# Row buffers in one turning order, the fourth row block loaded at chunk 13, and re-laid first chunks of pass 0, in a decoder layer kernel on 8 cores

## The chip, the cores and the metric

The kernel runs on the 8 cores of one Trainium2 chip, the same program on each. The metric is device time in microseconds, of the slowest core. In the texts TensorE is PE, VectorE DVE, ScalarE ACT, GpSimd POOL and SyncE SP, as the profile writes them. SP here does nothing but wait and issue transfers.

## What is computed

One layer of a hybrid decoder, for 4096 prompt rows per core and 16 sample rows per core, with a width of 1024 and a feed-forward width of 2816:

```python
def decoder_layer(x, lp, mk, mv, conv_buf, h0, swa_cache):
    B, T, _ = x.shape
    x = x + 0.5 * rms_norm(swiglu(rms_norm(x, lp['ln_ffn1_pre']), lp['w_ffn1_in'], lp['w_ffn1_out']), lp['ln_ffn1_post'])
    xn = rms_norm(x, lp['ln_mix_pre'])
    q_swa, k_swa, v_swa, q_mem, x_rnn, g_rnn = jnp.split(xn @ lp['w_in'], IN_SPLITS, axis=-1)
    ...
    o = jnp.concatenate([o_swa, o_mem, o_rnn], axis=-1) @ lp['w_out']
    x = x + rms_norm(o, lp['ln_mix_post'])
    x = x + 0.5 * rms_norm(swiglu(rms_norm(x, lp['ln_ffn2_pre']), lp['w_ffn2_in'], lp['w_ffn2_out']), lp['ln_ffn2_post'])
    return x, nk, nv, new_conv, h_last

def swiglu(x, w_in, w_out):
    gate, up = jnp.split(x @ w_in, 2, axis=-1)
    return (jax.nn.silu(gate) * up) @ w_out
```

Between the feed-forward parts lie sliding-window attention with sinks, attention over 256 memory rows, and a gated linear recurrence.

## The kernel before

The prompt is cut into 8 tiles of 512 rows, tile 8 (SMP) is the 16 sample rows. There are 15 passes over feed-forward weights: pass 0 does the first feed-forward part of tiles 0 and 1 and the sample rows, passes 1 to 6 that of tiles 2 to 7, passes 7 to 14 the second part of tiles 0 to 7. A pass has 22 chunks of 128 hidden columns. The points of the program are (pass, "g", tile, chunk), 8 gate matmuls, (pass, "u", tile, chunk), 8 up matmuls, and then (pass, "o", s, q), the output matmuls of row block s (128 rows) in six parts. In pass 0 the two tiles share the weights: `chunk_order` lets tile 1 follow tile 0 by LAG = 6 chunks, so chunks 0 to 6 of tile 0 come first, then one chunk of tile 1 and one of tile 0 in turns.

`plan` writes down, for each point, the events that every engine carries out behind its matmuls: "load" and "store" (SP moves a row block of 128 x 1024 between memory and a row buffer `xsb`), "sq" (ACT squares a block with its row sums; POOL makes 1/sqrt from them in two steps, `rstd`), "xn" (ACT scales the block into bf16), "tr" (PE transposes it in 8 matmuls, DVE evicts it with the gain, `evict`), "res" and "add" (DVE, block of the way out). PRE_LOAD, PRE_SQ and PRE_XN give the chunks at which the next pass's four blocks are loaded, squared and scaled. The mixing part (attention, recurrence) is spread as small events ("op", "P", "U", "S") over passes 1 to 13; its own rows have the buffers 3 to 6. Each engine goes through the points in order and waits on semaphores, so what stands behind a waiting instruction on its engine stands too.

Row buffers: the four blocks of the way in have buffers 0, 1, 2, 2, and those of the way out take them by their number modulo 3 (modulo 4 in pass 0), from 0. `load_x` on SP waits until the buffer's earlier user is done: for a block of the way in that is its "xn", for one of the way out that its store has landed.

Weights: 17 pieces of 1 MB (bf16) a pass, 11 for gate and up (two chunks each), 6 for the output, in a ring of 7. In pass 0 POOL loads them from the f32 weights with a cast (`load_piece`), SP stores each as bf16 (`keep_piece`, at KEEP_AT), and later passes load the stored ones on SP. Piece n + 7 waits until the last user of piece n is done, and until piece n is stored. ACT issues few transfers.

At the start SP asks for the four blocks of tile 0, POOL for pieces 0 and 1 when block 3 has landed; ACT computes two small constants, then squares and scales the four blocks; PE transposes them through the one bank psT; SP asks for tile 1's four blocks and the sample rows when piece 0 has landed; they are squared and scaled at chunks 1 to 5 of tile 0.

## Time and profile before

| | |
|---|---|
| 3 runs | median 2395.7 us, lowest 2391.98 us, highest 2575.5 us |
| the profiled execution | 2390.48 us, its span on the slowest core (5) 2388.9 us |
| spans of the cores | 2368.2 to 2388.9 us |
| PE busy | 2328.5 us (97%) in 13594 matmuls |
| DVE, ACT, POOL busy | 1219.1 us, 1012.9 us, 198.5 us |
| granted PE clock | 0.994 to 0.997 by core |
| moved by DMA | 512.19 MB, 214 GB/s |
| chain that ended last | PE 89%, DMA 6%, ACT 2% |

How to read it: PE is busy almost throughout, so the time is its matmuls plus the stretches in which it waits or in which its clock is lower. The other engines are busy half of the time or less; they matter where PE waits for them. A busy share of an engine tells nothing of that; the waits of PE and the chain that ended last do.

### The profile page before, as it was taken

To read this page: it belongs to the slowest core of one execution; us is meant where nothing else is said; L and a number is where in the kernel's file an instruction comes from. 1 tells how busy PE (TensorE), PEld (TensorE's weight loads), DVE (VectorE), ACT (ScalarE), POOL (GpSimd) and SP (SyncE) were. 2 spreads that over 40 slices of the span, in tenths; PEclk is the share of its full clock that TensorE was granted. 3 is DMA by queue.
4 is the path that set the end of the run, shared out by engine and by line. 5 is a ranking of instruction groups with operands and counts; after the bars stand their busy time and mean duration, and the time that the engine had idled before them with its cause. 6 is when DMAs were issued, how large, how long until landed. Compare 5 with 4: busy or idle time off the path is not lost.

```text
span 2388.9 us, 39945 instructions; the slowest of 8 cores (2368.2 to 2388.9 us)
## 1 busy us (share of the span) xinstructions
PE 2328.5 (97%) x13594; PEld 1152.5 (48%) x13594; DVE 1219.1 (51%) x2395; ACT 1012.9 (42%) x2141; POOL 198.5 (8%) x475
## 2 busy tenths in 40 slices
PE   6999999999999999999999999999899999999998
PEld 2665444444444444444444444444344444444584
DVE  3343447445753755475467547553335753754333
ACT  4131236534652753465256337433235732743111
POOL 2011100010010001001000100010000010000000
PEclk9999999999999999999999999999999999999999
DMA  8989876894877859768786563696856566557552
GB/s 172 228 195 231 271 227 197 247 266 151 255 243 216 239 161 269 251 192 229 229 234 226 200 250 141 222 252 188 270 187 207 198 213 229 204 166 254 185 190 90
DMA packets 94743, 512.19 MB, mean 214 GB/s; under 512 B 14176, under 2 KB 14592, under 8 KB 53776
## 3 DMA queue, kind: packets, MB, share of 16 engines
q1 hardware_dynamic: 81584, 427.14, 52.0%
q0 software_dynamic: 7632, 47.32, 13.3%
q10 hardware_dynamic: 5328, 35.17, 4.6%
q8 instruction: 114, 1.87, 0.3%
q14 instruction: 85, 0.70, 0.1%
HBM read 483.61 MB, written 93.20 MB: 241 GB/s over the span
## 4 chain that ended last, share of the span: by engine, by line
PE 89%; DMA 6%; ACT 2%; issue 1%; DVE 1%; POOL 0%; SPq 0%; ACTq 0%; DVEq 0%; POOLq 0%
PE ps L739 41%; PE ps L781 19%; PE ps L890 6%; PE ps L730 6%; PE ps L769 5%; PE ps L865 4%; PE psT L704 2%; PE psT L924 2%; DMA arena<-x_mid 1%; DMA x_mid<-xsb 1%; DMA ring<-w_ff 1%; DMA xsb<-x_prompt 1%; PE ps L939 1%; PE ps L907 1%; PE ps L886 1%
## 5 line engine op out<-in xcount | busy, mean ns | idle before, releaser
L739 PE MATMUL ps<-xF,ring 128*128 128x512 bf16 x4928 | 1130.1, 382 | 1.8 <-DVE xF L1411 1.6
L739 PEld LDWEIGHTS ps<-xF,ring 128*128 128x128 bf16 x4928 | 471.0, 98 | 557.5 <-issue 34.8
L781 PE MATMUL ps<-ring,gT 128*128 128x512 bf16 x2068 | 473.4, 380 | 5.0 <-DMA ring<-scr_ff 2.8
L1482 DVE SCALAR_TENSOR_TENSOR tb<-tb,ps 128x512 f32<-128x512 f32 (+1 forms) x352 | 241.9, 687 | 451.7 <-ACT tb L1182 367.6
L1182 ACT ACTIVATE tb<-ps 128x512 f32<-128x512 f32 x308 | 183.8, 597 | 433.4 <-PE ps L739 422.6
L1486 DVE TENSOR_TENSOR gT<-tb,ps 128x512 bf16<-128x512 f32 (+1 forms) x330 | 227.4, 689 | 171.2 <-PE ps L739 140.8
L781 PEld LDWEIGHTS ps<-ring,gT 128*128 128x128 bf16 x2068 | 196.3, 98 | 233.0 <-issue 16.2
L1158 ACT ACTIVATE junk<-ps 128x1024 bf16<-128x1024 f32 (+1 forms) x96 | 98.1, 1022 | 302.5 <-PE ps L781 196.4
L1249 ACT ACTIVATE arena<-ps,ust 128x256 bf16<-128x256 f32 (+1 forms) x384 | 177.0, 471 | 68.1 <-DVE ust L1533 41.6
L1772 POOL TENSOR_SCALAR stat<-stat 128x1 f32<-128x1 f32 (+1 forms) x199 | 47.4, 238 | 1801.9 <-ACT junk L1158 924.7
L890 PE MATMUL ps<-xM,wmix 128*128 128x512 bf16 x704 | 166.3, 379 | 1.3 <-DVE arena L1447 1.3
L1447 DVE SCALAR_TENSOR_TENSOR tb<-ps,stat,gpost 128x1024 f32<-128x1024 f32 x50 | 64.2, 1283 | 166.6 <-POOL stat L1775 166.5
L769 PE MATMUL ps<-ring,gT 128*128 128x512 bf16 x572 | 130.9, 379 | 0.0
L1533 DVE CUSTOM_DVE_ANT_0 ps<-ps,mask,sinkn 128x256 f32<-128x256 f32 (+1 forms) x256 | 107.9, 484 | 35.6 <-PE ps L907 35.6
L1411 DVE TENSOR_TENSOR xF<-psT,cs 128x1024 bf16<-128x1024 bf16 (+1 forms) x61 | 73.6, 1206 | 93.3 <-PE psT L704 93.2
L865 PE MATMUL ps<-wmix,arena 128*128 128x512 bf16 (+1 forms) x528 | 119.3, 379 | 0.3 <-DVE arena L1447 0.3
L1775 POOL TENSOR_TENSOR stat<-stat,neg_half 128x1 f32<-128x1 f32 (+1 forms) x199 | 114.8, 577 | 29.6 <-POOL stat L1772 0.4
L1271 ACT ACTIVATE arena<-psT 128x1024 bf16<-128x1024 bf16 (+1 forms) x96 | 97.8, 1018 | 44.0 <-PE psT L924 44.0
L1133 ACT ACTIVATE xnb<-xsb,stat 128x1024 bf16<-128x1024 f32 (+1 forms) x85 | 97.1, 1142 | 39.9 <-POOL stat L1775 26.1
L1123 ACT ACTIVATE junk<-xsb 128x1024 bf16<-128x1024 f32 (+1 forms) x85 | 89.5, 1052 | 52.7 <-DMA xsb<-x_mid 47.2
L890 PEld LDWEIGHTS ps<-xM,wmix 128*128 128x128 bf16 x704 | 68.5, 98 | 82.7 <-issue 1.8
L704 PE MATMUL psT<-ident,xnb 128*128 128x128 bf16 (+1 forms) x808 | 63.6, 223 | 38.3 <-ACT xnb L1133 33.0
(205 smaller groups left out, 1848.9 us busy)
## 6 DMA issues: line engine op xcount, KB each, us to landing
ring<-scr_ff SPq DMA_DIRECT2D x238, 1024.0 KB, 8.5
xsb<-x_mid SPq DMA_DIRECT2D x96, 512.0 KB, 6.2
xsb<-x_prompt SPq DMA_DIRECT2D x64, 512.0 KB, 10.4
x_mid<-xsb SPq DMA_DIRECT2D x48, 512.0 KB, 8.0
ring<-w_ff POOLq DMA_DIRECT2D x17, 1024.0 KB, 13.9
scr_ff<-ring SPq DMA_DIRECT2D x17, 1024.0 KB, 14.5
scr_ff<-w_ff POOLq DMA_DIRECT2D x17, 1024.0 KB, 13.6
arena<-x_mid SPq DMA_DIRECT2D x32, 512.0 KB, 7.9
```

The lines of the kernel that those rows point to most:

```text
L704: m = pe.transpose(out=psT[:, kc * 128:kc * 128 + pn], in_=xnbuf(job)[0:pn, kc * 128:(kc + 1) * 128], identity=ident[0:pn, 0:pn])
L730: m = pe.matmul(ps[:, k + h, 0:HW], lhsT=w[:, kc, c0:c0 + 128], rhs=x[:, kc, h * HW:(h + 1) * HW], start=kc == 0, stop=kc == 7)
L739: m = pe.matmul(ps[:, k, :], lhsT=w[:, kc, c0:c0 + 128], rhs=x[:, kc, 0:NT], start=kc == 0, stop=kc == 7)
L769: m = pe.matmul(ps[0:pn, pk + h, :], lhsT=lt, rhs=out_piece(n)[:, fc % 4, h * 512:(h + 1) * 512], start=fc == 0, stop=fc == NFC - 1)
L781: m = pe.matmul(ps[0:pn, pk + half, :], lhsT=lt, rhs=out_piece(n)[:, fc % 4, half * 512:(half + 1) * 512], start=fc == 0, stop=fc == NFC - 1)
L865: m = pe.matmul(ps[0:pn, SB[half], :], lhsT=lt, rhs=wmix[:, c0:c0 + 512], start=ch == 0, stop=ch == 7)
L890: m = pe.matmul(ps[:, b, :], lhsT=w[:, kc, c0:c0 + 128], rhs=xM[:, kc, :], start=kc == 0, stop=kc == 7)
L1182: i = act.activation(out=tb[:, k, 0:NT], in_=ps[:, bank, :], func=AF.Tanh, scale=0.5)
L1249: i = act.activation(out=Pb[:, u % 2, c, c0:256], in_=sc, func=AF.Exp, scale=-1.0 if kind == "swa" else 1.0, bias=st[:, 0, c:c + 1], accum ...
L1482: i = dve.scalar_tensor_tensor(out=t, in0=t, scalar=1.0, in1=gate, op0=ALU.add, op1=ALU.mult)
L1486: i = dve.tensor_tensor(out=out, in0=t, in1=up, op=ALU.mult)
L1775: i = pool.tensor_tensor(out=r[0:pn], in0=v[0:pn], in1=neg_half[0:pn], op=ALU.pow)
```

## The change

1. Row buffers. `row_slot` gives the blocks of later passes, way in and way out alike, buffers 0 to 2 in the order in which they are loaded: four in, four out, four in, and so on. In pass 0 the way out starts with buffer 1 of 4, and the fourth block of the way in has buffer 0.
2. The fourth block is loaded at chunk 13, not 16, and squared at chunk 17, not 20.
3. Pass 0: LAG is 4, and in a turn the chunk of tile 1 comes ahead of that of tile 0. The sample rows are asked for right behind tile 0's, tile 1's behind the first gate chunk of tile 0 rather than behind piece 0. Tile 1's blocks are squared at chunks 1 and 2 and scaled at chunks 2 and 3; the transposes stand at chunk 3.
4. At the start DVE squares blocks 1 and 3 of tile 0, and 2 and 3 of tile 1 (`sq_dve`; the squares themselves go to columns of gT0 that are not in use yet). Both tiles' blocks are transposed into four banks (psT, 4, 5, 6), not one. ACT's constants move behind the rows, with a small exp ahead of them.
5. POOL issues piece 0 when block 1 has landed, piece 1 behind two rstd steps, piece 2 when block 1 of tile 1 has landed.

The core of the diff:

```diff
-LAG = 6
+LAG = 4
+FIRST_SQ_AT = [("g", 0, 1), ("g", 0, 2), ("u", 0, 2), ("u", 0, 2)]
+FIRST_XN_AT = [("u", 0, 2), ("g", 0, 3), ("u", 0, 3), ("u", 0, 3)]
+FIRST_TR_AT = [("g", 0, 3), ("u", 0, 3), ("u", 0, 3), ("u", 0, 3)]
...
     for x in range(NFC + lag):
+        if x >= lag:
+            out.append((1, x - lag))
         if x < NFC:
             out.append((0, x))
-        if x >= lag:
-            out.append((1, x - lag))
...
-PRE_LOAD = (4, 6, 8, 16)
-PRE_SQ = (10, 12, 14, 20)
+PRE_LOAD = (4, 6, 8, 13)
+PRE_SQ = (10, 12, 14, 17)
...
-    start_jobs = [("pre", 0, 0, s) for s in range(4)] + [("pre", 0, 1, s) for s in range(4)] + [("pre", 0, SMP, 0)]
+    start_jobs = [("pre", 0, 0, s) for s in range(4)] + [("pre", 0, SMP, 0)] + [("pre", 0, 1, s) for s in range(4)]
...
+    def row_slot(p, job):
+
+        if p == 0:
+            return job[3] % 3 if job[0] == "pre" else (1 + out_subs(0).index((job[2], job[3]))) % 4
+        turn[0] += 1
+        return (turn[0] + 1) % 3
...
-                elif job[0] == "pre":
-                    xs_order.append((job, 4 if job[2] == SMP else min(job[3], 2)))
+                elif job[0] == "pre" and job[2] == SMP:
+                    xs_order.append((job, 4))
                 else:
-                    xs_order.append((job, out_subs(PTS[n][0]).index((job[2], job[3])) % (4 if PTS[n][0] == 0 else 3)))
+                    xs_order.append((job, row_slot(PTS[n][0], job)))
...
+    SQ_DVE = [start_jobs[1], start_jobs[3], start_jobs[7], start_jobs[8]]
+    TR_BANK = {("pre", 0, ti, s): (TBK, 4, 5, 6)[s] for ti in range(2) for s in range(4)}
...
-        for i in range(5):
-            if i < 4:
-                sq(start_jobs[i])
-            if i:
-                xn(start_jobs[i - 1])
...
+        def sq_dve(job):
+
+            k = SQ_DVE.index(job)
+            x_in[xs_of[job]].wait_ge(dve, job)
+            if k:
+                ss_dve.wait_ge(dve, SQ_DVE[k - 1])
+            i = dve.tensor_tensor_reduce(out=gT0[:, NFC - 2:NFC, 0:NT], in0=halves(xs(job)), in1=halves(xs(job)), scale=1.0 / 1024,
+                                         scalar=0.0, op0=ALU.mult, op1=ALU.add, accum_out=st3(job)[0])
+            ss_dve.then_inc(i, job)
...
         rstd(start_jobs[0])
-        x_in[3].wait_ge(pool, start_jobs[3])
+        x_in[1].wait_ge(pool, start_jobs[1])
         load_piece(0)
+        for job in start_jobs[1:3]:
+            rstd(job)
         load_piece(1)
-        for job in start_jobs[1:4]:
-            rstd(job)
+        rstd(start_jobs[3])
+        rstd(start_jobs[4])
...
             if p == 0 and kind == "g" and a == 0:
-                if b == 0:
-                    ring_sig(0).wait_ge(pool, 0)
+                if b == 2:
+                    x_in[xs_of[start_jobs[6]]].wait_ge(pool, start_jobs[6])
                     load_piece(2)
-                elif b == 2:
-                    ring_sig(1).wait_ge(pool, 1)
+                elif b == 3:
                     load_piece(3)
...
         for i, job in enumerate(start_jobs):
-            if i == 4:
-                ring_sig(0).wait_ge(sp, 0)
+            if i == 5:
+                gate_mm.wait_ge(sp, (0, 0, 0))
             load_x(job)
```

In the program of TensorE, the first transposes and matmuls before (psT is the one transpose bank, xF the transposed rows of tile 0, ring the weight pieces):

```order
L704 MATMUL psT<-ident,xnb 128x128 [waits xn_done,xnT_done]
L704 MATMUL psT<-ident,xnb 128x128 x7
L739 MATMUL ps<-xF,ring 128x512 [waits xnT_done,ring_cast0]
L739 MATMUL ps<-xF,ring 128x512 x31
L739 MATMUL ps<-xF,ring 128x512 [waits ring_cast1,gate_done]
```

and now:

```order
L728 MATMUL ps<-ident,xnb 128x128 [waits xn_done]
L728 MATMUL ps<-ident,xnb 128x128 x7
L763 MATMUL ps<-xF,ring 128x512 [waits xnT_done,ring_cast0]
L763 MATMUL ps<-xF,ring 128x512 x15
L728 MATMUL psT<-ident,xnb 128x16 [waits xn_done]
```

A transpose no longer waits for the eviction of the one before it (xnT_done), and the sample rows are transposed behind chunk 0.

In the program of DVE, from the start to tile 1's evictions, now (L1452 is the square, a reduce with its sum; L1443 an eviction, L1524 and L1528 the two products of a chunk; arena holds tile 1's transposed rows):

```order
L1452 ISA gT,stat<-xsb 128x2x512 [waits x_in3,ss_dve]
L1452 ISA stat 128x1
L1443 TENSOR_TENSOR arena<-psT,cs 128x8x128 [waits tr_mm]
L1524 SCALAR_TENSOR_TENSOR tb<-tb,ps 128x512 [waits tanh_done]
L1528 TENSOR_TENSOR gT<-tb,ps 128x512 [waits gate_done,up_mm]
L1443 TENSOR_TENSOR arena<-ps,cs 128x8x128 [waits tr_mm] x3
L1524 SCALAR_TENSOR_TENSOR tb<-tb,ps 128x528 [waits tanh_done]
```

Before, DVE had no squares, and one eviction stood behind each chunk's products; now three stand together behind those of chunk 3.

In the program of POOL, the weight pieces before, in the order 4, 5, 6, 7, 8 with the rstd steps of tile 1's last block and the sample rows between them (ring_cast2 says that piece 2 has landed, up_mm that TensorE is done with a chunk, scr0_0 that piece 0 is stored):

```order
L1784 DMA ring<-w_ff0 128x4096 [waits ring_cast2]
L1772 TENSOR_SCALAR stat<-stat 128x1 [waits ss_done]
L1775 TENSOR_TENSOR stat<-stat,neg_half 128x1 [waits v_done]
L1784 DMA ring<-w_ff0 128x4096 [waits ring_cast3]
L1772 TENSOR_SCALAR stat<-stat 16x1 [waits ss_done]
L1775 TENSOR_TENSOR stat<-stat,neg_half 16x1 [waits v_done]
L1784 DMA ring<-w_ff0 128x4096 [waits ring_cast4]
L1784 DMA ring<-w_ff0 128x4096 [waits up_mm,scr0_0]
L1784 DMA ring<-w_ff0 128x4096 [waits up_mm,scr0_1]
```

and now, pieces 3, 4, 7, 5, 6 and 8:

```order
L1830 DMA ring<-w_ff0 128x4096
L1830 DMA ring<-w_ff0 128x4096 [waits ring_cast2]
L1830 DMA ring<-w_ff0 128x4096 [waits up_mm,scr0_0]
L1830 DMA ring<-w_ff0 128x4096 [waits ring_cast3]
L1830 DMA ring<-w_ff0 128x4096 [waits ring_cast4]
L1830 DMA ring<-w_ff0 128x4096 [waits up_mm,scr0_1]
```

Piece 7, which waits for a chunk of tile 1 and for a store, has moved ahead of pieces 5 and 6.

## Rows read from the trace of the kernel before

**Rows 1.** The page: busy us (share of the span) x instructions.
```profile
PE 2328.5 (97%) x13594; PEld 1152.5 (48%) x13594; DVE 1219.1 (51%) x2395; ACT 1012.9 (42%) x2141; POOL 198.5 (8%) x475
```
**Rows 2.** Waits of PE over the span: us in total, times, longest.
```profile
PE psT L704 <- ACT xnb L1133: 33.0, 7, 12.3
```
**Rows 3.** PE in order of time: start, us, what [idle before <-releaser].
```profile
12.34 1.01 PE L704 MATMUL psT<-ident,xnb 128*128 128x128 bf16 x8 [12.34 <-ACT xnb L1133]
...
23.50 13.29 PE L739 MATMUL ps<-xF,ring 128*128 128x512 bf16 x48 [1.58 <-DVE xF L1411]
40.53 1.01 PE L704 MATMUL psT<-ident,xnb 128*128 128x128 bf16 x8 [3.73 <-ACT xnb L1133]
41.33 6.03 PE L739 MATMUL ps<-xF,ring 128*128 128x512 bf16 x16
...
60.42 3.76 PE L730 MATMUL ps<-arena,ring 128*128 128x264 bf16 x32 [1.07 <-DVE arena L1411]
64.01 2.32 PE L739 MATMUL ps<-xF,ring 128*128 128x512 bf16 x10
...
476.46 1.01 PE L704 MATMUL psT<-ident,xnb 128*128 128x128 bf16 x8 [2.42 <-ACT xnb L1133]
...
1723.00 1.01 PE L704 MATMUL psT<-ident,xnb 128*128 128x128 bf16 x8 [8.95 <-ACT xnb L1133]
```
**Rows 4.** Two stretches: us, busy of each engine, PEclk, DMA share, GB/s.
```profile
25.50:27.50 2.00, 2.00 (x6) 0.73 (x5) 0.00 (x0) 0.34 (x1) 0.00 (x0) 1.00 1.00 143
...
42.50:44.50 2.00, 2.00 (x6) 0.73 (x5) 1.15 (x2) 1.01 (x1) 0.51 (x1) 0.50 1.02 164
```
**Rows 5.** Chain that ended last, first 60 us: start, us, what.
```profile
2.44 9.07 DMA xsb<-x_prompt
...
12.12 10.99 DMA ring<-w_ff
...
23.18 13.51 DMA xsb<-x_prompt
```
**Rows 6.** DMA issues from 1 to 1.2 us: KB each, us to landing.
```profile
xsb<-x_prompt SPq DMA_DIRECT2D x1, 512.0 KB, 5.7
```
**Rows 7.** The other engines in order of time, first 20 us.
```profile
8.71 1.04 ACT L1123 ACTIVATE junk<-xsb 128x1024 bf16<-128x1024 f32 x1
...
10.02 0.22 POOL L1772 TENSOR_SCALAR stat<-stat 128x1 f32<-128x1 f32 x1 [7.94 <-ACT junk L1123]
...
11.04 1.15 ACT L1133 ACTIVATE xnb<-xsb,stat 128x1024 bf16<-128x1024 f32 x1
...
13.46 1.23 DVE L1411 TENSOR_TENSOR xF<-psT,cs 128x1024 bf16<-128x1024 bf16 x1 [4.31 <-PE psT L704]
```
**Rows 8.** Two lines of the kernel: duration ns min/median/max, first and last start.
```profile
L1775 POOL TENSOR_TENSOR stat<-stat,neg_half x199: 557/567/1445, 10.4 to 2378.1; 128x1 f32<-128x1 f32 x193, 16x1 f32<-16x1 f32 x6
...
L1467 DVE TENSOR_TENSOR xsb<-xsb,tb x51: 1214/1219/1227, 214.2 to 2380.2; 128x1024 f32<-128x1024 f32 x50, 16x1024 f32<-16x1024 f32 x1
```
**Rows 9.** DMA issues of the first 70 us, the sample rows (issued at 25.33 us).
```profile
xsb<-x_sample SPq DMA_DIRECT2D x1, 64.0 KB, 17.7
```
**Rows 10.** The page's costliest groups: xcount | busy us, mean ns | idle before.
```profile
L1482 DVE SCALAR_TENSOR_TENSOR tb<-tb,ps 128x512 f32<-128x512 f32 (+1 forms) x352 | 241.9, 687 | 451.7 <-ACT tb L1182 367.6
```
**Rows 11.** DMA issues from 48.5 to 49 us, the store of piece 0.
```profile
scr_ff<-ring SPq DMA_DIRECT2D x1, 1024.0 KB, 16.2
```
**Rows 12.** Waits of SP over the span: us in total, times, longest us.
```profile
SPq L73 <- DMA x_mid<-xsb: 135.9, 25, 13.4
...
SPq L73 <- DMA y_prompt<-xsb: 61.4, 15, 18.1
```
**Rows 13.** Chain from 440 to 480 us: start, us, what.
```profile
441.70 11.42 DMA x_mid<-xsb
...
453.60 18.99 DMA arena<-x_mid
```
**Rows 14.** DMA share in tenths, 1665 to 1725 us in 40 slices.
```profile
DMA  4999999999999999999999999998899999999714
```

More of the change, by code:

```diff
@@ L247, in plan @@
                     put((p, "g", x, PRE_XN[s]), "xn", job)
-    for i in range(5):
-        job = ("pre", 0, 1, i) if i < 4 else ("pre", 0, SMP, 0)
-        put((0, "g", 0, (1, 2, 3, 4, 5)[i]), "sq", job)
-        put((0, "u", 0, (1, 2, 3, 4, 5)[i]), "xn", job)
-        put((0, "u", 0, (2, 3, 4, 5, 6)[i]), "tr", job)
+    put((0, "u", 0, 0), "tr", ("pre", 0, SMP, 0))
+    for i in range(4):
+        job = ("pre", 0, 1, i)
+        put((0,) + FIRST_SQ_AT[i], "sq", job)
+        put((0,) + FIRST_XN_AT[i], "xn", job)
+        put((0,) + FIRST_TR_AT[i], "tr", job)
     for k in range(9):
@@ L453, in emit @@
     ss_done = sig("ss_done")
+    ss_dve = sig("ss_dve")
+    table_in = sig("table_in")
     v_done = sig("v_done")
@@ L628, in emit @@
     held_tmp = {}
-    job_list = list(start_jobs[:4])
+    job_list = list(start_jobs[:5])
     for evs in AT:
@@ L653, in emit, with turned @@
             held_tmp[side] = job
+    SQ_DVE = [start_jobs[1], start_jobs[3], start_jobs[7], start_jobs[8]]
+    TR_BANK = {("pre", 0, ti, s): (TBK, 4, 5, 6)[s] for ti in range(2) for s in range(4)}
+    def turned(job):
+        k = TR_BANK.get(job, TBK)
+        return psT[:] if k == TBK else ps[:, k, :].bitcast(BF16)
     def st3(job):
@@ L701, in tr @@
             xn_done.wait_ge(pe, job)
-            bk.take(pe, TBK, (xnT_done, job))
+            bk.take(pe, TR_BANK.get(job, TBK), (xnT_done, job))
+            dst = turned(job)
             for kc in range(8):
-                m = pe.transpose(out=psT[:, kc * 128:kc * 128 + pn], in_=xnbuf(job)[0:pn, kc * 128:(kc + 1) * 128],
+                m = pe.transpose(out=dst[:, kc * 128:kc * 128 + pn], in_=xnbuf(job)[0:pn, kc * 128:(kc + 1) * 128],
                                  identity=ident[0:pn, 0:pn])
@@ L815, in carrying_bank @@
                 return (4, 2, 0)[(2 * fc + (kind == "u")) % 3]
-            alone = fc - (NFC - LAG)
+            alone = fc - (NFC - LAG) - 1
             if alone < 0:
@@ L1118, in sq @@
         def sq(job):
+            if job in SQ_DVE:
+                return
             _, g, ti, s = job
@@ L1359, in act_program @@
         c_in[2].then_inc(act.dma_start(out=sinkb[:], in_=sinks.partition_broadcast(128)), "sinks", 16)
+        lam = cs[:, rgv_c + 6:rgv_c + 8]
+        set_up.wait_ge(act, "half")
+        i = act.activation(out=rgc[:, 6, 0:1], in_=neg_half[:], func=AF.Exp)
+        table_in.then_inc(i, "exp")
+        sq(start_jobs[0])
+        xn(start_jobs[0])
+        sq(start_jobs[2])
+        for i in (1, 2, 3):
+            xn(start_jobs[i])
+        sq(start_jobs[4])
+        xn(start_jobs[4])
         c_in[1].wait_ge(act, "cs")
-        lam = cs[:, rgv_c + 6:rgv_c + 8]
+        table_in.wait_ge(act, "exp")
         i = act.activation(out=rgc[:, 6, :], in_=lam, func=AF.Exp, scale=-1.0)
@@ L1366, in act_program @@
         set_act.then_inc(i, "ln")
-        for i in range(5):
-            if i < 4:
-                sq(start_jobs[i])
-            if i:
-                xn(start_jobs[i - 1])
         set_up.wait_ge(act, "all")
@@ L1721, in sample @@
                     s_dve.then_inc(i, ("om", pm))
+        sq_dve(start_jobs[1])
+        sq_dve(start_jobs[3])
+        for job in start_jobs[:4]:
+            evict(job)
         c_in[1].wait_ge(dve, "cs")
@@ L1729, in dve_program @@
         set_dve.then_inc(i, "rgc")
-        for job in start_jobs[:4]:
-            evict(job)
         c_in[2].wait_ge(dve, "sinks")
@@ L1741, in dve_program @@
                     evict(ev[1])
+                elif ev[0] == "sq" and ev[1] in SQ_DVE:
+                    sq_dve(ev[1])
                 elif ev[0] == "sqp" and ev[1][2] == SMP:
@@ L1827, in sample @@
                 mb_in[mb(g)].then_inc(pool.dma_start(out=MB[mb(g)], in_=mem_vp[g + 2]), ("v", g + 2), 16)
-        pool.memset(neg_half[:], -0.5)
+        set_up.then_inc(pool.memset(neg_half[:], -0.5), "half")
         i = pool.memset(tb[:, 0, :], 1.0)
```

5 lines of the change are left out of this document (3 added, 2 removed).

## The prediction

> **What bounds the kernel now.** I began with TensorE's busy time on core 5, the slowest: 2328.5 us, 97% of the span of 2388.9 us [rows 1]. So TensorE sets the end, and a change that leaves its matmuls as they are, as this one does, can win or lose only in the 60 us in which it isn't busy, and in the stretches where its clock is down.
>
> Where those 60 us lie is in the waits of TensorE [rows 2]: 33.0 us of them on normalised rows from ScalarE, in 7 waits, 12.3 us the longest. The order in time of its work [rows 3] places them. 12.34 us pass before the first transpose, transposes with gaps follow up to 23.50 us, and 3.73 us are idle ahead of 40.53 us; tile 1 begins at 60.42 us. Much later 2.42 us are idle ahead of 476.46 us and 8.95 us ahead of 1723.00 us. The windows [rows 4] add what an idle stretch costs afterwards: behind the 3.73 us the granted clock is 0.50 (the level of 1.2 GHz). In matmuls: the one at 41.33 us ran 16 in 6.03 us, the one at 64.01 us 10 in 2.32 us; 16 at full clock would be 3.7 us, so the restart cost some 2.5 us (I take 0.43 us for each slow one and 0.216 us for each quick one, 13 of them slow: 2.8 us). The first 48 matmuls took 13.29 us [rows 3], again 2.9 us over 48 x 0.216, though the window from 25.5 us shows no lower clock [rows 4]. The chain that ended last in the first 60 us [rows 5] names three transfers: rows of tile 0 (9.07 us), weight piece 0 (10.99 us, from 12.12 us), rows of tile 1 (13.51 us, from 23.18 us).
>
> **The start, up to the first matmul.** Piece 0 was issued only when all four row blocks had landed, at 12.12 us, and landed at 23.11 us; the last eviction ended at about 23.3 us. Two chains end together, so either alone gives nothing, and the change shortens both. Piece 0 now waits for row block 1 and stands behind the first rstd on POOL. The first block landed at 1.06 + 5.7 = 6.8 us [rows 6], the fourth at 11.5 us [rows 5], so the second at about 8.4 us. From the square of a block to POOL's first step go 10.02 - 8.71 = 1.3 us, the two steps take 0.22 us [rows 7] and 0.57 us [rows 8], with hand-overs of 0.2 us: 9.1 us. Plus 10.99 us: 20.1 us. The other chain: the normalising of block 1 no longer stands behind a second square on ScalarE, VectorE squares blocks 1 and 3, and the four transposes go to four banks, so none waits for an eviction. ScalarE squares block 0 until 8.0 us, normalises it from 9.1 us, squares block 2 until 11.5 us and normalises three more, 1.15 us each [rows 7]: 15.2 us with the hand-overs; VectorE's four evictions (1.23 us each, [rows 7]) start when its second square is over, at 12.8 us, and end at 17.7 us. The square on VectorE is not in the trace. Bounds: 1.04 us, ScalarE's square [rows 7], and two plain adds of two SBUF tensors of that size, 2.44 us [rows 8]. I take 1.3 us, as one pass with a sum behind it is nearest to the one add of 1.22 us; at 2.44 us the evictions end at 18.9 us, still before piece 0. So piece 0 decides, and the first matmul comes at 20.3 us instead of 23.50 us: 3.2 us.
>
> GpSimd's own steps beside a VectorE instruction that reads two SBUF tensors are a case that the start of the old kernel doesn't have. The slowest of 199 pow steps took 1.445 us against a median of 0.567 us [rows 8]; if that were such a meeting, one rstd and the issue behind it come 0.9 us later, and the gain of the start falls to 2.3 us. The Trainium skill (GPSIMD Engine Reference, Key points) speaks against this change here: GpSimd shares its SBUF interfaces with VectorE and contends with instructions of two SBUF inputs, which both new squares are. By the row's median nothing is lost; by that rule the sum below would come out 0.9 us higher, at 2389 us. I take none, as little more than the first rstd's 0.8 us lies beside the first square (from 8.4 us).
>
> **Tile 1.** Its rows are asked for after the first gate chunk, at 20.3 + 8 x 0.43 = 23.7 us, no sooner in time than before (23.18 us), but LAG 4 needs them after 4 chunks of tile 0, not 7. What helps is that piece 2 isn't issued until block 1 of tile 1 has landed, where before it was issued with the rows. Bounds for the last block: 10.5 us from the first request as at the start (1.06 to 11.51 us, [rows 5]), so 34.2 us, and as before, where the sample row at the end of that queue landed at 25.3 + 17.7 = 43.0 us [rows 9], 19.8 us after the first request, so 43.5 us. Only piece 1 shares the engines and ends about 28 us, so I take 35 us. Then the rows hide. TensorE's 4 chunks with the transposes end at 20.3 + 13 x 0.43 + 51 x 0.216 + 0.8 = 37.7 us. VectorE is late next: product of up 2 until 34.5 us, two squares until 37.2, eviction of block 0 until 38.4, the two products of chunk 3 (0.69 us each, [rows 10]) until 39.8, three evictions until 43.5 us. TensorE waits from about 40.1 us; tile 1 begins at 43.6 us. An idle stretch of 3.5 us is as long as the 3.73 us one, so I charge 2.8 us for the restart. Now both kernels at one point: before, tile 1 began at 60.42 us with 7 chunks of tile 0 done; now with 4, and 3 chunks are 48 x 0.216 = 10.4 us. 43.6 + 2.8 + 10.4 = 56.8 us against 60.42 us: **3.6 us gained**. Bounds: 6.4 us if the clock stays up in the wait; a loss of 1 us if the rows land as late as 43 us (square, rstd, normalising, transpose, eviction behind them take 5 us: 48.4 + 2.8 + 10.4 = 61.6 us).
>
> **The rest of pass 0.** The same matmuls, in another order. GpSimd's queue isn't the same: piece 7 (which waits for chunk 1 of tile 1 and for the store of piece 0) now stands ahead of pieces 5 and 6. It is held by the store. A piece alone lands in 11.0 us [rows 5], and takes 7.3 us of all engines (1.05 MB at 143 GB/s with a DMA share of 1.00, [rows 4]). Piece 2 is issued at some 32 us, when block 1 is there, and lands near 43 us, piece 3 near 50 us. The store of piece 0 waits for piece 3. It took 16.2 us [rows 11], so 66 us at most, about 62 us as fewer pieces share the engines. Piece 5 follows 0.6 us later and lands 11.0 + 7.3 = 18 us later, up to 25 us with stores and rows beside it: 80 to 91 us. TensorE wants it for chunk 10 of tile 0 at 46.4 + 6 x 7.05 + 3.6 = 92.3 us (a pair of chunks is 64.01 - 60.42 + 3.45 us). So 1 to 12 us of slack cover it, and I charge nothing. If the cover goes, TensorE waits and its clock falls.
>
> **Later passes: the turning row buffers.** Before, the first row load of a pass (chunk 4) took the buffer whose store had been issued 5 points earlier, and SP, which is served in order, stood until the store had landed; everything behind it stood too. SP waited 135.9 us for x_mid stores and 61.4 us for y_prompt stores, 18.1 us the longest [rows 12]. In the new order that load takes a buffer stored two blocks earlier. How much reaches TensorE? Of its waits only two stand behind such a stall. Ahead of 476.46 us: a store of 11.42 us ended at 453.12 us, the mixing part's load behind it was issued at 453.60 us and took 18.99 us [rows 13]. It could go 3.8 us sooner, more than the 2.42 us idle. But the queue ahead of it wasn't empty, so an earlier issue may wait in the queue instead: half of 2.42 + 2.8 us, 2.6 us, less for cores without that gap; I take 1 us. Ahead of 1723.00 us (8.95 us idle): SP stood behind a y_prompt store, its longest wait of 18.1 us. But the third row load stands at chunk 8, ahead of the load that TensorE waits for, and by the new order it takes that very store's buffer. The wait moves there, and the DMA engines are busy at eight or nine tenths through almost the whole stretch [rows 14]: I take 0. The fourth block's load at chunk 13 ends SP's wait for ScalarE at chunk 16, where no wait of TensorE stands: 0.
>
> **Sum.** 3.6 + 1 = 4.6 us off the profiled execution, whose own time is 2390.5 us: 2386 us. The median of the runs, 2395.7 us, is 5 us above that and the lowest, 2391.98 us, 1.5 us, so I add 2 us: **2388 us**. About 2%, 48 us, is what a measurement of this kernel can tell from no change.
>
> **Rivals.** (a) The start gains, the later passes too: the gap at 1723 us closes because SP is no longer held at chunk 4, so its queue is emptier at chunk 8. For it: those 18.1 us. Against: the saturated DMA and the wait at chunk 8. It gives 8.95 + 2.8 us more: about 2376 us. (b) Tile 1's rows land as late as before, since piece 1 holds the engines: no gain at the start, 2393 us. (c) Slower: piece 5 lands after 92 us, because piece 7 stands ahead of it and waits for a store. It decides from a store that lands later than 66 us or from pieces more than 12 us apart. The price is the lateness plus 2.8 us: 8 us late gives 10.8 - 4.6 = 6 us above, 2399 us. (d) The shifted buffers do nothing at all and the start's 3.6 us vanish in the row and weight waits behind pass 0: 2393 us, as (b). The DMA-bound gap at 1723 us is the place where such a gain could be given back.
>
> **How the numbers follow.** Forecast 0.52 (own range 2381 to 2394), (a) 0.16, (b) with (d) 0.18, (c) 0.14. The range reaches from (a), less 2 us, to (c): 2374 to 2401 us. A change by 48 us would need something that no row holds; each side gets 0.01.
>
> **What would show it.** Right: first matmul near 20.3 us, piece 0 issued near 9 us; tile 1's first matmul near 43.6 us after some 3.5 us idle, with a granted clock of 0.5 behind it; no SP wait for a store ahead of the loads at chunk 4; a wait of 7 to 9 us near 1719 us. Wrong: a wait of TensorE on a weight piece between 85 and 110 us; a square on VectorE above 2 us; the gap at 1723 us gone.

## The result and the profile after

| | before | after |
|---|---|---|
| runs | 20, median 2392.82 us | 20, median 2391.38 us, lowest 2384.58 us |
| ratio of undisturbed runs | | 0.9982 [0.9973, 0.9990], 4.3 us faster |
| the profiled execution | 2390.48 us | 2384.99 us |
| spans of the cores | 2368.2 to 2388.9 us | 2365.2 to 2383.5 us |

Many runs of the changed kernel fell in the chip's slower state, so its median says little and the ratio, of undisturbed runs alone, is what counts. Forecast were 2388 us and a gain of 4.6 us, far within 2%; the measured 4.3 us is as small. The slowest core is now 7; I compare core 5 with the rows of before, which are of core 5, wherever times of one core matter.

The busy line of the page (core 7), which answers to [rows 1]:

```profile
PE 2325.9 (98%) x13594; PEld 1152.2 (48%) x13594; DVE 1223.5 (51%) x2403; ACT 1009.6 (42%) x2134; POOL 200.6 (8%) x475
```

The matmuls are the same in number; DVE has the four squares more. The longest waits of TensorE on core 5 now, as in [rows 2] (us in total, times, longest):

```profile
PE psT L728 <- ACT xnb L1159: 22.7, 4, 10.1
PE ps L728 <- ACT xnb L1159: 4.6, 5, 1.7
PE ps L763 <- DMA ring<-w_ff: 3.3, 1, 3.3
...
PE ps L805 <- DMA ring<-scr_ff: 3.1, 1, 3.1
PE ps L754 <- DVE arena L1443: 2.5, 1, 2.5
```

The wait on scaled rows has shrunk from 33.0 us to 27.3 us (22.7 and 4.6), and the waits on single evictions at the start are gone from this core. A wait on weight piece 0 at the start is new, and the one on VectorE's evictions of tile 1, 1.07 us before [rows 3], is 2.5 us. TensorE of core 5 in order of time, as in [rows 3] (start, us, what, idle before and releaser):

```profile
10.06 1.01 PE L728 MATMUL psT<-ident,xnb 128*128 128x128 bf16 x8 [10.06 <-ACT xnb L1159]
...
20.36 5.95 PE L763 MATMUL ps<-xF,ring 128*128 128x512 bf16 x16 [3.29 <-DMA ring<-w_ff]
...
39.16 0.61 PE L728 MATMUL ps<-ident,xnb 128*128 128x128 bf16 x8 [1.20 <-ACT xnb L1159]
40.20 0.61 PE L728 MATMUL ps<-ident,xnb 128*128 128x128 bf16 x8 [0.43 <-ACT xnb L1159]
43.27 6.55 PE L754 MATMUL ps<-arena,ring 128*128 128x264 bf16 x32 [2.47 <-DVE arena L1443]
```

Behind the idle time the clock is down, as in [rows 4] (stretch; us, busy of PE, PEld, DVE, ACT, POOL; PEclk, DMA share, GB/s): the 32 matmuls took 6.55 us where the same 32 take 3.76 us later on, 2.8 us more.

```profile
44.00:46.00 2.00, 2.00 (x11) 1.34 (x10) 0.00 (x0) 0.00 (x0) 0.00 (x0) 0.50 1.00 160
46.00:48.00 2.00, 2.00 (x11) 1.34 (x10) 0.19 (x1) 0.61 (x1) 0.00 (x0) 0.50 1.05 168
```

The chain that ended last on core 5, first 60 us, as in [rows 5]: rows, square, rstd, then piece 0 and TensorE; only then VectorE's squares and evictions.

```profile
1.07 5.27 DMA xsb<-x_prompt
...
8.11 0.48 POOL stat L1821
8.59 0.56 issue
9.15 11.08 DMA ring<-w_ff
20.23 0.14 issue
20.36 5.95 PE ps L763 x16
...
34.33 1.22 DVE gT L1452
```

The waits of SP for stores (core 7), as in [rows 12]:

```profile
SPq L76 <- DMA x_mid<-xsb: 122.1, 20, 13.4
...
SPq L76 <- DMA y_prompt<-xsb: 26.5, 11, 5.2
```

SP's longest y_prompt wait fell from 18.1 us to 5.2 us. TensorE gained nothing by it. "The late gap" is from here on the idle time of TensorE around the wait ahead of 1723.00 us in [rows 3]. The chain of core 7 near it now:

```profile
1675.13 25.23 DMA y_prompt<-xsb
...
1700.42 0.32 SPq L1988
...
1700.79 13.48 DMA xsb<-x_mid
```

A y_prompt store takes 25.23 us, SP issues the row loads when it has landed, and TensorE's transpose comes at 1718.34 us on this core after 9.30 us idle.

How long SP was held there matters for what follows. Before, it waited 13.2 to 18.4 us for that store on every core. Now it waits 2.9 to 3.2 us on cores 0, 3, 5 and 7, and not at all on cores 1, 2, 4 and 6; yet TensorE is idle on those four too, for 5.65 to 8.85 us. On core 2 SP goes straight from a weight load to the row load (SP's issues, then the chain):

```profile
1679.16 0.32 SPq L2011 DMA_DIRECT2D ring<-scr_ff  x1
1679.57 1.05 SPq L1988 DMA_DIRECT2D xsb<-x_mid  x2
```

```profile
1680.00 16.13 DMA xsb<-x_mid
```

Counted back from the moment at which TensorE ran out of work, the load started 8.3 us ahead before and 9.8 us ahead now (means of eight cores), and took 12.8 us and 14.1 us. So 1.5 us of earlier issue went nearly whole into a slower transfer, and the gap stayed.

**A measure for all that follows.** The slowest core isn't the same one in each execution. So I read three points of TensorE's order of work on all eight cores and took the mean: the first matmul with weights, the first output matmul of pass 0, and the transposes of the mixing part near 277 us that follow a 2 us wait on "DVE xM". A fourth number is the idle time of TensorE from 1685 to 1740 us. "Points" is the gain at 277 us plus the gain in the late gap, against before; the last column is the ratio of runs, taken of 2392 us.

| kernel | first matmul | first output matmul | near 277 us | late gap | points, us | ratio [interval] | us |
|---|---|---|---|---|---|---|---|
| before | 23.23 | 196.14 | 280.90 | 8.71 | | | |
| after | 19.65 | 192.30 | 276.33 | 8.40 | 4.9 | 0.9982 [0.9973, 0.9990] | 4.3 |
| e1 | 19.30 | 191.79 | 275.71 | 8.63 | 5.3 | 0.9983 [0.9971, 0.9996] | 4.1 |
| e2 | 23.37 | 195.94 | 280.39 | 8.12 | 1.1 | 0.9988 [0.9978, 0.9997] | 2.9 |
| e3 | 19.29 | 188.42 | 272.34 | 8.36 | 8.9 | 0.9955 [0.9942, 0.9968] | 10.8 |
| e4 | 19.69 | 192.49 | 276.40 | 2.27 | 10.9 | 0.9953 [0.9936, 0.9969] | 11.2 |
| e5 | 19.13 | 189.20 | 273.12 | 2.29 | 14.2 | 0.9941 [0.9925, 0.9956] | 14.1 |
| e6 | 19.16 | 189.06 | 273.06 | 1.53 | 15.0 | 0.9939 [0.9926, 0.9952] | 14.6 |
| e7 | 19.26 | 191.00 | 275.22 | 8.58 | 5.8 | 0.9980 [0.9969, 0.9991] | 4.8 |
| e8 | 21.90 | 194.51 | 278.78 | 8.65 | 2.2 | 0.9997 [0.9987, 1.0008] | 0.7 |
| e9 | 19.17 | 189.29 | 273.49 | 2.14 | 14.0 | 0.9938 [0.9922, 0.9954] | 14.8 |
| e10 | 19.64 | 191.41 | 275.48 | 2.31 | 11.8 | 0.9947 [0.9931, 0.9963] | 12.7 |
| e11 | 19.33 | 192.37 | 276.29 | 8.82 | 4.5 | 0.9982 [0.9973, 0.9992] | 4.3 |
| e12 | 21.90 | 194.31 | 279.65 | 8.41 | 1.6 | 0.9986 [0.9976, 0.9996] | 3.3 |

In every row the points stand within 2 us of the ratio, which itself is open by 2 to 4 us either way. So two places, pass 0 and the late gap, hold nearly all of what these kernels differ by. A difference of under 1 us between two rows means nothing: e3 and e5 are the same kernel up to some 1600 us and differ by 0.8 us at 277 us. Each row is one profiled execution.

### The profile page after: what moved, and what is told of

Same layout as the page of the kernel before. It is cut to its first block, busy times and chain, and to the rows that moved or that the text cites. A ratio compares the mean times of both kernels' runs of the same rounds, so it can differ in the third digit from the quotient of the medians.

```text
span 2383.5 us, 39972 instructions; the slowest of 8 cores (2365.2 to 2383.5 us)
## 1 busy us (share of the span) xinstructions
PE 2325.9 (98%) x13594; PEld 1152.2 (48%) x13594; DVE 1223.5 (51%) x2403; ACT 1009.6 (42%) x2134; POOL 200.6 (8%) x475
## 4 chain that ended last, share of the span: by engine, by line
PE 88%; DMA 6%; ACT 2%; issue 2%; DVE 1%; POOL 0%; ACTq 0%; SPq 0%; DVEq 0%; POOLq 0%
PE ps L763 40%; PE ps L805 19%; PE ps L754 7%; PE ps L914 6%; PE ps L793 4%; PE ps L889 4%; DMA xsb<-x_mid 3%; PE psT L948 2%; PE psT L728 2%; DMA y_prompt<-xsb 1%; PE ps L963 1%; PE ps L931 1%; PE ps L910 1%; DMA arena<-mem_vp 1%; DMA ring<-scr_ff 1%
## 5 line engine op out<-in xcount | busy, mean ns | idle before, releaser
L1524 DVE SCALAR_TENSOR_TENSOR tb<-tb,ps 128x512 f32<-128x512 f32 (+1 forms) x352 | 241.8, 687 | 439.7 <-ACT tb L1208 359.0
L1528 DVE TENSOR_TENSOR gT<-tb,ps 128x512 bf16<-128x512 f32 (+1 forms) x330 | 227.5, 689 | 171.0 <-PE ps L763 139.8
L1443 DVE TENSOR_TENSOR xF<-psT,cs 128x1024 bf16<-128x1024 bf16 (+1 forms) x58 | 69.9, 1205 | 82.2 <-PE psT L728 82.2
L1606 DVE TENSOR_SCALAR arena<-arena,ust 128x256 bf16<-128x256 bf16 (+1 forms) x384 | 83.8, 281 | 10.4
```

Source lines behind the costliest of these rows:

```text
L1524: i = dve.scalar_tensor_tensor(out=t, in0=t, scalar=1.0, in1=gate, op0=ALU.add, op1=ALU.mult)
L1528: i = dve.tensor_tensor(out=out, in0=t, in1=up, op=ALU.mult)
```

## The experiments

**e1, the changed kernel without the turning buffers** (slots as before, fourth block at chunk 16), and **e2, the kernel before with them alone**.

```diff
-PRE_LOAD = (4, 6, 8, 13)
-PRE_SQ = (10, 12, 14, 17)
+PRE_LOAD = (4, 6, 8, 16)
+PRE_SQ = (10, 12, 14, 20)
...
-                elif job[0] == "pre" and job[2] == SMP:
-                    xs_order.append((job, 4))
+                elif job[0] == "pre":
+                    xs_order.append((job, 4 if job[2] == SMP else min(job[3], 2)))
                 else:
-                    xs_order.append((job, row_slot(PTS[n][0], job)))
+                    xs_order.append((job, out_subs(PTS[n][0]).index((job[2], job[3])) % (4 if PTS[n][0] == 0 else 3)))
```

e2 makes the opposite edit on the kernel before.

> The changed kernel with the old row buffers and the fourth block's load and square back at chunks 16 and 20; the start of pass 0 stays new. Theory 1 (the start gives nearly all): the wait of TensorE before the transpose at about 278 us ends as early as in the changed kernel (mean over cores 276.3 us, before 280.9 us), the ratio to the kernel before is 0.998 to 0.999. Theory 2 (the turning buffers give it): the ratio is 1.000 and the milestone at 278 us is that of the changed kernel, but it is given back between 300 and 1700 us. In both, SP stands again behind a y_prompt store ahead of the load at chunk 4, 15 to 20 us at the longest, and the 8 to 10 us wait of TensorE near 1715 us stays.

> The kernel before with the turning row buffers and the fourth block at chunk 13 alone; the start of pass 0 is the old one. Theory 1: ratio 0.9995 to 1.000 (at most 1 us, from the gap near 476 us), the start as before (first matmul at 23 to 24 us, tile 1 at 56 to 60 us), longest SP wait for a y_prompt store down from 18.1 us to some 5 us, and the wait near 1720 us still 7 to 10 us because it moves to chunk 8. Theory 2: ratio 0.998 like the whole change. A third outcome, that the buffers alone cost time, would be a ratio above 1.0005.

Measured: e1 0.9983, e2 0.9988. SP's waits in e1 are those of before (core 6 shown), and the late gap is the same with either set of buffers:

```profile
SPq L76 <- DMA y_prompt<-xsb: 62.2, 15, 19.1
```

At 476 us, where I had put 1 us, the idle time between 300 and 500 us is 1.68 us on the mean of the cores before, 1.11 us after, 1.69 us in e1 and 1.74 us in e2: the two kernels with the turning order stand on either side. SP did what I had counted on there. Behind the x_mid store at 438.14 us it now issues the mixing part's load within 8.38 us (core 5; 11.90 us before, 453.60 - 441.70 us):

```profile
438.14 0.46 SPq L1999 DMA_DIRECT2D x_mid<-xsb  x1
...
446.52 0.92 SPq L1988 DMA_DIRECT2D arena<-x_mid  x2
```

e2's ratio is lower than I expected, and by its interval (0.9978 to 0.9997) e2 is faster than the kernel before; its trace gains 0.5 us at 277 us and 0.6 us in the late gap. But e1, where the same edit is undone, loses nothing, nor does e6 below. The turning order took 35 us of waits for y_prompt stores from SP and gave TensorE at most 1 us or so, which only one of three comparisons shows.

**e3, LAG = 5, and e11, LAG = 6**, each on the changed kernel.

```diff
-LAG = 4
+LAG = 5
```

> The changed kernel with tile 1 five chunks behind tile 0, not four, so one more chunk of tile 0 (3.5 us) runs before tile 1 is needed. If VectorE's chain (squares, products, three evictions in a row) is what TensorE waits for at 40 to 44 us, that chunk fills the idle 2.5 us, tile 1 starts at about 44 us on core 5 with the clock still up, and the whole gains the idle time and the 2.8 us of the slow restart: some 4 to 6 us, ratio to the kernel before 0.996. If it is a transfer that comes with the work of tile 1 (piece 2, asked for at 32 us), TensorE waits for that piece instead and the ratio stays 0.998.

> The changed kernel with LAG = 6, as before the change. Theory 1 (with the new order of transfers tile 1's rows are there at 37 us whatever LAG is; LAG 4 makes TensorE wait for VectorE, LAG 5 and 6 for piece 2 at chunk 4): like e3, 0.9950 to 0.9965, piece 2 waited for 2 to 3 us near 42.5 us. Rival (LAG 4 is what brings the gain, since tile 1's chunks use pieces 0 and 1 again while piece 2 is under way): 0.9985 or above, with longer waits for pieces 2 and 3.

Measured: e3 0.9955, e11 0.9982. With LAG 5 tile 0's chunk 4 stands where TensorE waited for tile 1's evictions. That wait is gone on every core; on four of eight TensorE now waits 0.8 to 2.3 us for piece 2 at that place (core 5):

```profile
38.95 0.61 PE L728 MATMUL ps<-ident,xnb 128*128 128x128 bf16 x8 [1.20 <-ACT xnb L1159]
39.99 0.61 PE L728 MATMUL ps<-ident,xnb 128*128 128x128 bf16 x8 [0.43 <-ACT xnb L1159]
42.85 5.07 PE L763 MATMUL ps<-xF,ring 128*128 128x512 bf16 x16 [2.25 <-DMA ring<-w_ff]
```

The first output matmul comes 3.9 us sooner than with LAG 4, so VectorE's chain at tile 1 was what the changed kernel waited for. I expected the same of LAG 6, and that fell. e11 has the wait for piece 2 too (1.76 us ahead of 43.10 us on core 0), and two more waits that neither LAG 4 nor 5 has:

```profile
52.80 3.76 PE L754 MATMUL ps<-arena,ring 128*128 128x264 bf16 x32 [0.94 <-DVE gT L1528]
...
194.57 3.40 PE L805 MATMUL ps<-ring,gT 128*128 128x512 bf16 x15 [1.07 <-DVE arena L1528]
```

They stand on every core and are 2 us of the 4.0 us by which LAG 6 lies behind LAG 5 at the first output matmul. Both are on products of VectorE, the first where tile 1 starts, the second where its last chunks run alone; why they come with 6 and not with 5 wasn't tried. Of the rest, the wait for piece 2 has 0.6 us: 1.2 us on the mean of the cores, 0.6 us in e3. e11 also says what the shorter lag of the change was worth by itself: nothing, as LAG 6 gives the changed kernel's ratio and its first output matmul (192.37 and 192.30 us).

**e4, the late row load asked for sooner**: on the changed kernel, block 0 of the tile that follows the sample rows is loaded at the sample part's step 10 instead of behind the loads of the step where SP stood.

```diff
     def sec_loads(ev):
         out = []
+        if ev == ("S", 10):
+            out.append(("pre", 1, tile_next(SMP), 0))
...
-                if k == 0 and (prev == SMP or t == SMP):
+                if k == 0 and t == SMP:
...
         def sample(k):
+            for job in sec_loads(("S", k)):
+                load_x(job)
```

> The changed kernel with one load moved: the first row block of tile 6 in the mixing part is asked for by SP at sample step 10 (about 1635 us), not at chunk 8 of pass 10 behind the load that waits for the y_prompt store. Theory 1 (issue order behind a full queue is what makes it late): the 8 to 10 us wait of TensorE near 1715 us goes or shrinks below 2 us, and with the 2.8 us of the slow restart the kernel gains 9 to 12 us against the changed one: ratio to the kernel before 0.994. Rival (the bytes of that stretch set the time): the wait comes back at the next block or at a weight piece within 30 us, and the ratio stays 0.997 to 0.998.

Measured: 0.9953. The late gap falls from 8.40 us to 2.27 us, everything ahead of it stays as it was. Against the changed kernel that is 6.0 us by the points and 6.9 us by the ratio, less than the 9 to 12 us that I expected. SP issues the load at 1622.02 us on core 5, where the changed kernel issued it at 1694.58 us:

```profile
1622.02 0.42 SPq L1990 DMA_DIRECT2D xsb<-x_mid  x1
```

What is left is another wait behind the same store (core 5, the chain, then TensorE's order):

```profile
1678.35 25.33 DMA y_prompt<-xsb
...
1704.63 14.65 DMA xsb<-x_mid
```

```profile
1721.33 3.57 PE L765 MATMUL ps<-xF,ring 128*128 128x512 bf16 x8 [3.08 <-DVE tb L1526]
```

The store still takes 25 us and SP still stands behind it; only TensorE no longer needs what is queued there. That doesn't make the wait the cause of the gap: it held SP for 3.2 us at most, and on four cores not at all. The edit did two things at once. It moved the load more than 70 us ahead in SP's program, and out of the stretch in which the DMA engines were full. These are their windows, e4 behind the new place and the changed kernel behind the old one (core 5; the last three numbers are PEclk, DMA share, GB/s):

```profile
1630.00:1640.00 10.00, 10.00 (x77) 5.01 (x75) 5.54 (x6) 2.15 (x3) 1.41 (x3) 1.00 0.26 65
```

```profile
1690.00:1700.00 10.00, 10.00 (x48) 4.10 (x46) 2.75 (x4) 0.60 (x1) 0.00 (x0) 1.00 1.00 351
```

So the gap could be closed from SP's program, with the same transfers; how much of the 6 us a place just ahead of the held load would give was not run.

**e5, e3 and e4 together, and e6, the same with the old row buffers.**

> Both single edits on the changed kernel: LAG = 5 instead of 4, and the row block whose load stood behind the held chunk 8 load is asked for at sample step 10. Theory 1 (two separate waits of TensorE, one at 40 us behind VectorE, one near 1715 us behind SP's order of issue): the gains add up, 0.9982 - 0.0027 - 0.0029 = 0.9926 of the time before, about 2375 us; no idle above 1.5 us at 43 us and no gap above 4 us near 1715 us on any core. Rival (what bounds the passes behind pass 0 is the DMA traffic, and any gain of the start is given back at row and weight waits): no better than the better of the two, 0.995 or above.

> The kernel of e5 with the row buffers and the fourth block as in the kernel before (0, 1, 2, 2 in and the number modulo 3 out; loaded at chunk 16, squared at 20). Theory 1 (the turning buffers only move a wait of SP, no wait of TensorE hangs on it): within 0.001 of e5, 0.9921 to 0.9936. Rival (the turning order pays once the late load no longer stands behind chunk 8, as the store of a buffer must then have landed sooner): 0.0015 or more above e5, with SP's longest y_prompt wait back at 18 us or more and a gap of TensorE above 4 us near 1715 us.

Measured: e5 0.9941, e6 0.9939. By the points the two gains add up: 4.0 us of LAG 5 (after to e3) and 6.0 us of the row (after to e4) on top of 4.9 us make 14.9 us; e5 has 14.2 us and e6 15.0 us. The ratio of e5 is above the 0.9926 that I expected, with the interval just reaching it, and on cores 0 and 6 TensorE still waits 2.3 us for piece 2, where I expected no idle above 1.5 us. And in e6, with the late load out of its way, the turning order again gains nothing over the old buffers. Both kernels beat the one before and the changed one (0.9982).

**e7, the changed kernel with all squares on ScalarE.**

```diff
-    SQ_DVE = [start_jobs[1], start_jobs[3], start_jobs[7], start_jobs[8]]
+    SQ_DVE = []
...
-        sq(start_jobs[0])
-        xn(start_jobs[0])
-        sq(start_jobs[2])
-        for i in (1, 2, 3):
-            xn(start_jobs[i])
+        for i in range(4):
+            sq(start_jobs[i])
+            if i:
+                xn(start_jobs[i - 1])
+        xn(start_jobs[3])
...
-        sq_dve(start_jobs[1])
-        sq_dve(start_jobs[3])
```

> The changed kernel with all squares of both tiles on ScalarE. Theory 1 (piece 0 sets the first matmul, VectorE's squares and evictions set tile 1's): first matmul unchanged at 20 to 22 us where piece 0 decides, up to 1.5 us later where the evictions decided; VectorE is free 2.6 us sooner at tile 1, but ScalarE then squares and scales four blocks in a row, so tile 1 begins within 1 us of now: ratio to the changed kernel 1.000 to 1.0008. Rival (GpSimd is held up by VectorE's squares, its steps of 1.3 to 1.45 us beside them against 0.57 us, and that is on the path): tile 1 begins 1 us or more sooner, ratio 0.9995 or less. In any case no GpSimd step above 0.7 us before 45 us.

Measured: 0.9980, and 1.1 us sooner than the changed kernel at 277 us, which is hardly more than two executions of one kernel differ by there. The first matmul is where it was. TensorE's idle ahead of tile 1 is shorter (core 0; 2.47 us in the changed kernel):

```profile
43.05 6.03 PE L754 MATMUL ps<-arena,ring 128*128 128x264 bf16 x32 [1.74 <-DVE arena L1443]
```

The result lies between my theories: tile 1 begins 0.2 us sooner on the mean, not 1 us. The squares on VectorE are worth nothing at the first matmul: without them the last eviction ends at 19.45 us on core 0, still ahead of piece 0 (20.68 us).

**e8, the changed kernel with piece 0 issued as late as before, and e12, the kernel before with piece 0 issued early.**

```diff
-        x_in[1].wait_ge(pool, start_jobs[1])
+        x_in[3].wait_ge(pool, start_jobs[3])
         load_piece(0)
```

> The changed kernel with piece 0 issued when row block 3 has landed, as before the change, everything else as changed. Theory 1 (the first matmul waits for piece 0, whose 10.2 to 11 us from issue to landing don't depend on when it is issued): issue about 2.8 us later, near 13.4 us, first matmul at 23 to 24.5 us, all milestones behind it as much later, ratio to the changed kernel 1.0009 to 1.0013. Rival (rows and piece share the queues: issued later, the piece lands faster, and the rows do too): first matmul less than 1.5 us later, ratio 1.0005 or less.

> The kernel before with one part of the change alone: piece 0 issued when block 1 has landed and piece 1 behind two rstd steps; one transpose bank, squares on ScalarE, LAG 6, the tile 1 rows behind piece 0 as before. Theory 1 (my prediction's reading: two chains end together, either alone gives nothing): piece 0 lands near 20 us, but the four evictions, one after another through one bank, 2.48 us apart, end at 22 to 23.3 us; first matmul 0 to 1.3 us sooner than the 23.2 us mean of before. Tile 1's rows follow piece 0, some 2.5 us sooner, and the idle at 40.5 us shrinks by up to that: in all 0.5 to 2.5 us, ratio 0.9990 to 0.9998. Rival (the issue of piece 0 is the whole gain of the start): first matmul at 20.5 us or sooner, ratio 0.9985 or less.

Measured: e8 0.9997, e12 0.9986. In e8 the first matmul waits for piece 0 on every core and comes 2.25 us later than in the changed kernel on the mean (line of core 0):

```profile
23.46 5.98 PE L763 MATMUL ps<-xF,ring 128*128 128x512 bf16 x16 [3.86 <-DMA ring<-w_ff]
```

In e12 it waits for evictions, which follow each other through the one bank (core 3):

```profile
15.57 1.01 PE L704 MATMUL psT<-ident,xnb 128*128 128x128 bf16 x8 [1.48 <-DVE xF L1411]
18.06 1.01 PE L704 MATMUL psT<-ident,xnb 128*128 128x128 bf16 x8 [1.48 <-DVE xF L1411]
20.55 1.01 PE L704 MATMUL psT<-ident,xnb 128*128 128x128 bf16 x8 [1.48 <-DVE xF L1411]
23.15 13.48 PE L739 MATMUL ps<-xF,ring 128*128 128x512 bf16 x48 [1.58 <-DVE xF L1411]
```

Each of the two halves alone has 1.33 us at the first matmul (23.23 to 21.90 us), both together 3.58 us. In e8 I had expected the first matmul at 23 to 24.5 us; e12's 1.33 us is the edge of its 0 to 1.3 us. e8's ratio to the changed kernel is 1.0015, above my 1.0009 to 1.0013, and its points are 2.7 us behind; e12's ratio is 0.4 thousandths below the range I gave, with its interval over it.

**e9 and e10, piece 2 sooner**, on e5: in e9 when block 0 of tile 1 has landed, in e10 as soon as piece 0 has.

```diff
-                if b == 2:
-                    x_in[xs_of[start_jobs[6]]].wait_ge(pool, start_jobs[6])
+                if b == 1:
+                    x_in[xs_of[start_jobs[5]]].wait_ge(pool, start_jobs[5])
                     load_piece(2)
```

> The kernel of e5 with weight piece 2 issued when block 0 of tile 1 has landed, not block 1, and ahead of that block's rstd. With LAG 5 TensorE stood at 42.5 us for piece 2 (issued at 32.4 us on core 0, 2.3 us idle, then 16 matmuls in 6.36 us against 3.5 us at full clock). Theory 1 (that wait is the one that is late next): piece 2 issued near 29 us, no wait of TensorE on a weight piece before 60 us, 2 to 4 us sooner, ratio 0.9925 to 0.9935. Rival (the piece takes its share of the DMA engines from tile 1's rows, which land later): piece 2 lands less than 1.5 us sooner or the transposes come 1 us or more later, ratio 0.994 or above.

> The kernel of e5 with weight piece 2 issued as soon as piece 0 has landed, as before the change, some 3 us ahead of tile 1's rows. Theory 1 (the rows land soon because only piece 1 shares the engines with them, as I supposed when I put their landing at 35 us): rows 3 to 8 us later, last transposes of tile 1 at 43 us or later instead of 39.6 us, TensorE idle before them, ratio 0.995 to 0.997. Rival (the DMA engines have room for both): last transpose within 1 us of 39.6 us and no wait for piece 2, ratio 0.9935 or less.

Measured: e9 0.9938, no different from e5; e10 0.9947, and 2.4 us later than e5 at 277 us. On core 0, piece 2 was issued 9.9 us behind the first matmul in e9 (27.39 and 17.52 us), 12.3 us in e5 (32.37 and 20.05 us). The matmuls that need it began 22.1 us behind the first in e9, 22.4 us in e5: of 2.4 us, 0.3 us reached TensorE. A wait for piece 2 is left on four of eight cores (1.15 to 1.89 us), so my first theory, no such wait, is out; the ratio lies between the ranges of the two. In e10, whose ratio is just below the 0.995 to 0.997 that I expected, piece 2 is issued at 20.45 us and holds up tile 1's rows (core 0):

```profile
39.13 1.01 PE L730 MATMUL psT<-ident,xnb 128*128 128x128 bf16 x8 [4.80 <-ACT xnb L1161]
```

In e5 that transpose stood at 34.55 us, with no idle ahead of it. Rows and pieces share the DMA engines here, and who is issued first only decides who is late.

## Why the prediction was right, and where it was not

**The start.** Piece 0 was forecast to be issued at 9.1 us and to let the first matmul run at 20.3 us; core 5 shows 9.15 and 20.36 us, and piece 0 as what decides. On cores 1, 4 and 6 the last eviction decides, and TensorE starts at 18.43 to 19.24 us. The square on VectorE was put at 1.3 us; it took 1.22 us and 0.08 us for its sum. "So either alone gives nothing" failed: e12 shows 1.33 us for the earlier piece alone. I had missed that POOL, which stood for row block 3 before its rstd steps, is set free by the same edit. Before, rstd of block 1 came at 13.51 us (core 5) although its square was over at 11.1 us, and the second transpose came after 2.58 us idle. In e12 rstd of block 1 comes at 11.95 us (core 0), and the second transpose waits only for the eviction of the first, 1.48 us.

**GpSimd beside VectorE.** The case that I put at 0.9 us and took as none did come, but not where I had looked for it. On core 7:

```profile
11.93 0.57 POOL L1821 TENSOR_TENSOR stat<-stat,neg_half 128x1 f32<-128x1 f32 x1
...
13.26 1.23 DVE L1452 CUSTOM_DVE_ANT_0 gT<-xsb 128x1024 bf16<-128x1024 f32 x1 [1.87 <-DMA xsb<-x_prompt]
13.46 1.45 POOL L1821 TENSOR_TENSOR stat<-stat,neg_half 128x1 f32<-128x1 f32 x1
```

A pow step that begins inside the second square takes 1.45 us instead of 0.57 us, a plain step (the first of the two of an rstd) at 37.00 us on this core 1.29 us instead of 0.22 us. The pattern is sharp in the traces of after, e3, e4 and e5 (rstd steps up to 46 us, all cores): every step that begins at or behind the start of a square ends 0.07 to 0.09 us (plain) or 0.42 to 0.44 us (pow) behind the square's end, and a step that began even 0.01 us ahead of one keeps its usual time. With the squares on ScalarE (e7) no such step before 45 us is longer than 0.58 us on any core. That is the contention that the Trainium skill (GPSIMD Engine Reference, Key points) states. In tile 1 it hit block 2's rstd on every core (0.94 to 1.29 us), in tile 0 a step on three of eight. The rstd ahead of piece 0 ran clear of it, so where piece 0 decides, the first matmul lost nothing; on core 6, where the last eviction decides, a step that the third transpose hangs on was held for 1.1 us. At tile 1 VectorE has no break above 0.2 us from the squares to the last eviction (core 5), so there GpSimd's lateness isn't on the path. Whether e7 gains anything over the changed kernel is open.

**Tile 1.** Forecast: rows hidden, VectorE late next, tile 1 at 43.6 us, 2.8 us for the restart. Core 5: 43.27 us behind the evictions, and 2.8 us. The idle time itself is 4.10 us in three pieces, where 3.5 us were forecast as one. The forecast's 40.1 us for its start doesn't follow from its own terms: four chunks done at 37.7 us, three transposes of 0.6 us and tile 1 at 43.6 us leave 4.1 us. e3 shows by taking the wait away that it was VectorE's, e10 that the rows came in time because piece 2 came behind them.

**The rest of pass 0.** No wait for a weight piece between 85 and 110 us on any core, so the order of pieces 5, 6 and 7 cost nothing; rival (c) is out. By a place where the chunks of both tiles are done, the first output matmul, the gain is 3.84 us on the mean (core 5: 197.51 to 193.51 us, 4.0 us) against 3.6 us forecast. A further 0.7 us comes before 277 us. Of that 0.46 us, on the mean, is a wait that I had not listed, since it is short. Before, it stood on cores 0, 1, 4 and 5 (0.63 to 1.43 us); now it is on none. Core 5, kernel before:

```profile
203.07 2.32 PE L781 MATMUL ps<-ring,gT 128*128 128x512 bf16 x10 [0.64 <-DMA ring<-w_ff]
```

**Later passes.** The term of 1 us is not borne out by e1 and e6, though e2 alone can't exclude it. The step that failed is "half of 2.42 + 2.8 us". The load could indeed go 3.5 us sooner (3.8 us forecast), but I credited it with a wait of 2.42 us that stood on core 5 alone, and the idle time from 300 to 500 us has the same size with either set of buffers. That the gap ahead of 1723 us would stay was right (8.71 to 8.40 us), and so was the full DMA as a reason: the earlier issue was eaten by the slower transfer. The other reason, the wait that moves to the chunk 8 load, holds on four cores, for 3 us instead of 13 to 18 us; the other four have the gap without it. What I left out is that the load can stand elsewhere in SP's program: e4 took 6 us out of the gap in that way.

**The sum.** 4.6 us forecast, 4.3 us measured. That it came so near is in part luck: by the points pass 0 gave 4.6 us by 277 us where I had 3.6 us, and the buffers about nothing where I had 1 us. Each miss is about as large as the 0.8 us between two executions, so the split is less sure than the total. Where the gain came from is clearer: without the early piece 0 (e8) 2.45 us of the 4.6 us at 277 us are gone, and with piece 2 ahead of tile 1's rows (e10, at LAG 5) another 2.4 us are lost; the shorter lag (e11) and the squares on VectorE (e7) gave none of it. Rivals (b) and (d), no gain, are out by the interval; (a), the late gap closed, did not happen here, though e4 and e6 show that 6 to 7 of its 8.7 us were to be had.
